# Layer 1's second expert table: gathered rows against one straight read with dense coefficient matrices

## The chip, the cores and the metric

The kernel runs on one core of one Trainium2 chip. The metric is the time on the device in microseconds (us), the median of several executions; less is better.

## The reference, cut to what matters

A two-layer decoder trunk on 256 tokens of 1024 features, all float32. Each layer has a mixer and then an expert feed-forward part (PEER). For every token each of 8 heads picks 16 out of 16,384 experts; an expert is a row of table `peer_u` (dotted with the token) and a row of table `peer_v` (added to the token, weighted).

```python
DEPTH = 2; SEQ = 256; D_MODEL = 1024; PEER_HEADS = 8; PEER_N_KEYS = 128
PEER_N_EXPERTS = PEER_N_KEYS * PEER_N_KEYS; PEER_TOPK = 16; TOKEN_CHUNK = 128
def one_chunk(xc):                                  # 128 tokens
    q = (xc @ w_query).reshape(C, PEER_HEADS, 2, PEER_KEY_DIM)
    s = jnp.einsum('chpd,hpnd->chpn', q, subkeys)
    s1, i1 = lax.top_k(s[:, :, 0], PEER_TOPK); s2, i2 = lax.top_k(s[:, :, 1], PEER_TOPK)
    cand = s1[..., :, None] + s2[..., None, :]      # 16 x 16 candidates
    top_s, top_c = lax.top_k(cand, PEER_TOPK)
    idx = i1[top_c // 16] * PEER_N_KEYS + i2[top_c % 16]
    gate = jax.nn.softmax(top_s, axis=-1)
    act = gelu(einsum('chkd,cd->chk', u_tbl[idx], xc))
    return einsum('chk,chkd->cd', gate * act, v_tbl[idx])
```

Layer 0's mixer is a short gated convolution, layer 1's is stick-breaking attention whose keys and values come from the stream after layer 0. One table of one layer is 16,384 rows of 4 KB, 67 MB. One gather fetches one row for each of 128 tokens, 0.52 MB.

## The kernel before, in words

The 256 tokens are two chunks of 128, one token to a partition. The experts are worked through in 32 steps: step `n` is one head of one chunk of one layer. Steps 0 to 7 are layer 0 chunk 0, 8 to 15 layer 0 chunk 1, 16 to 23 layer 1 chunk 0, 24 to 31 layer 1 chunk 1 (`STEPS` = 32). A step has two groups of 8 rows (`GROUP` = 8, `GROUPS` = 2). There is no scheduler: each engine's instructions are written out in order, and semaphores join them. Of each step:

- POOL (`gather_group`, L654) issues 8 gathers of `peer_u` into `u_row`, each when the dot on the same slot is done, and 8 of `peer_v` into `v_row`, each when the slot's last use is done; so 32 gathers a step, through one queue.
- DVE (`dot_group`, L1717) multiplies each `u_row` with the token and sums it into `dots`, 16 times a step; between the groups it runs `find_experts` (L1652 to L1686) for the next step, whose row numbers the next gathers need. It also makes the coefficients (`coefficients`, L1733 and L1736) and adds every eighth `v_row` itself (`add_row`, L1708).
- ACT (`weigh`) takes the gelu of a group's dots (L1266), and turns each coefficient column into a diagonal matrix (L1274); `gates` takes the exponentials of the softmax (L1258).
- PE (`combine`, L897) multiplies each diagonal matrix with its `v_row`, two halves of 512 columns, and accumulates into `sums` in PSUM: 14 matmuls a group. A float32 matmul stands in the trace as two MATMUL instructions, so a group is x28 there.

```python
for k in range(g * GROUP, min(end, g * GROUP + BY_PE)):
    pe.wait_ge(diag_ready, PE_ROWS * n + BY_PE * g + k % GROUP + 1)
    pe.wait_ge(v_landed[k % V_SLOTS], 16 * (GROUPS * n + g + 1))
    for half in range(2):
        last = nc.tensor.matmul(sums[:, half, :], diag[:, k % GROUP, :],
                                v_row[k % V_SLOTS][:, half * 512:(half + 1) * 512], ...)
    last.then_inc(v_used, 1)
```

The attention of a chunk is cut into 16 slots (`mixer_slot`), one behind each group of eight dots of the other chunk's steps: chunk 0's slots lie in steps 8 to 15, chunk 1's in steps 16 to 23. In an odd slot 3, 5, 7 and 9 DVE's `softplus` (L1779) waits for ACT's `logs` (L1296 to L1299), which waits for PE's logits and for the reads of projections that stand before it on ACT. SP loads the weights of the projections in blocks of 1 MB into a ring (`blocks`, L613). At the end, steps 30 and 31 have a tail of their own (`combine_tail`, L909 and L916, L1932), and a final norm writes the output: chunk 0's norm has been done in step 24, chunk 1's comes last (L1936 to L1955, L1527, L620).

Of the kernel before, what the change touches and what calls it, by code (L numbers as in the profile page):

```python
# [11 lines left out]
P = 128  # L30
# [5 lines left out]
COLS = 256  # L36
# [7 lines left out]
def trunk(nc, x, norm_mix, norm_ffn, conv_w_in, conv_kernel, conv_w_out, norm_kv, w_kv,  # L44
# [19 lines left out]
    TAIL_PE = (8, 9, 10, 12)  # L64
    TAIL_DVE = (11, 13, 14)
# [193 lines left out]
    fills_of_scoring(1, 3, 3)  # L259

# [129 lines left out]
    with ExitStack() as ctx:  # L390
# [6 lines left out]

        ident = sb("ident", [P, P])
# [13 lines left out]
        xT = sb("xT", [P, KT, T])  # L412
        stat = sb("stat", [P, 6, CH])
        wring = sb("wring", [P, W_RING, KT, COLS])
        wkept = sb("wkept", [P, W_KEPT, KT, COLS])
        subT = sb("subT", [P, 2 * HEADS, KEYS])
        scores = sb("scores", [P, NH, 2 * KEYS])
# [21 lines left out]
        diag = soft_diag[:, 0:GROUP * P].rearrange("p (j k) -> p j k", k=P)  # L439

        keyT = sb("keyT", [P, KT, T])
        value = sb("value", [P, CH, D])
# [20 lines left out]
        rows = sb("rows", [P, U_SLOTS + V_SLOTS, D])  # L463
# [20 lines left out]
        conv_halo = sb("conv_halo", [P, NB, 2, TAPS - 1])  # L484
# [53 lines left out]
        chunk_added = sem("chunk_added")  # L538
        out_done = sem("out_done")
# [47 lines left out]

        @block.sync
        def _(sp):  # L590
            sp.dma_start(h[:, 0, :], x[0, 0:P, :]).then_inc(x_loaded[0], 16)
            for m, (w, rows, col) in enumerate(blocks):
# [13 lines left out]
                else:  # L606
                    k, count = (0, KT) if rows == KT else rows
                    if m < HALVED:
# [5 lines left out]
                                 w.rearrange("(k p) n -> p k n", p=P)[:, k:k + count, col:col + n]).then_inc(w_landed[w_slot[m]], 16)  # L614
            sp.wait_ge(normed, normed_count("final", 0))
# [9 lines left out]
        def _(pool):  # L625
# [48 lines left out]
            def gather_group(n, g):  # L674
# [6 lines left out]
                for j in range(GROUP):  # L681
                    pool.wait_ge(dot_done, GROUP * (K - 1) + j + 1)
                    gather(u_row, j, u_table, n, g * GROUP + j, u_landed)
                for j in range(GROUP):
                    if j < BY_PE:
                        pool.wait_ge(v_used, BY_PE * (K - 1) + j + 1)
                    else:
                        pool.wait_ge(v_added, K)
                    gather(v_row, j, v_table, n, g * GROUP + j, v_landed)

            first_group()
            for K in range(1, GROUPS * STEPS):
                gather_group(K // GROUPS, K % GROUPS)

        @block.tensor
        def _(pe):
# [205 lines left out]
            def combine_tail(n):  # L903

                for i, k in enumerate(TAIL_PE):
                    pe.wait_ge(diag_ready, PE_ROWS * n + BY_PE + i + 1)
                    pe.wait_ge(v_landed[k % V_SLOTS], 16 * (GROUPS * n + 2))
                    for half in range(2):
                        last = nc.tensor.matmul(sums[:, half, :], diag[:, k % GROUP, :],  # L909
                                                v_row[k % V_SLOTS][:, half * 512:(half + 1) * 512],  # L910
                                                start=False, stop=(half == 0 and k == TAIL_PE[-1]), skip_group_check=True)
                    last.then_inc(v_used, 1)
                k = TOPK - 1
                pe.wait_ge(diag_ready, PE_ROWS * n + BY_PE + len(TAIL_PE) + 1)
                pe.wait_ge(v_landed[k % V_SLOTS], 16 * (GROUPS * n + 2))
                nc.tensor.matmul(sums[:, 1, :], diag[:, k % GROUP, :], v_row[k % V_SLOTS][:, 512:D],  # L916
                                 start=False, stop=True, skip_group_check=True).then_inc(v_used, 1)

            def combine_pair(i):
                for b in range(2):  # L920
                    for g in range(GROUPS):
                        combine(2 * i + b, b, g)
# [244 lines left out]
            for c in range(CH):  # L1167
                for t in range(SLOTS):
# [3 lines left out]
                    combine(n, n % 2, t % GROUPS)  # L1172
                    mixer_slot(c, t)
            first = (STEPS - HEADS) // 2
            combine(2 * first, 0, 0)
            query_pair(1, 2)
            combine(2 * first, 0, 1)
            score_pair(1, 2)
            query_pair(1, 3)
            combine(2 * first + 1, 1, 0)  # L1180
            score_pair(1, 3)
            combine(2 * first + 1, 1, 1)
            for i in range(first + 1, STEPS // 2 - 1):
                combine_pair(i)
            for g in range(GROUPS):
                combine(STEPS - 2, 0, g)
            combine(STEPS - 1, 1, 0)
            combine_tail(STEPS - 1)
# [4 lines left out]
        def _(act):  # L1193
# [67 lines left out]
            def weigh(n, b, g, part=None):  # L1261

                js = range(GROUP) if part is None else range(part * GROUP // 2, (part + 1) * GROUP // 2)
                ks = slice(g * GROUP + js.start, g * GROUP + js.stop)
                act.wait_ge(dot_done, TOPK * n + ks.stop)
                nc.scalar.activation(gelu[b][:, ks], dots[b][:, ks], ACT.Gelu).then_inc(gelu_done, 1)  # L1266
                act.wait_ge(coef_ready, GROUPS * n + g + 1 + (part or 0))
                for j in js:
                    k = g * GROUP + j
                    if k not in TAIL_PE + (TOPK - 1,) if part is not None else j == BY_PE:  # L1270
                        continue
# [4 lines left out]
            def weigh_pair(i, last=False):  # L1276
                for b in range(2):
                    n = 2 * i + b
                    weigh(n, b, 0)
                    if not (last and b == 1):  # L1280
                        gates(n + 1, 1 - b)
                    if last and b == 1:
# [698 lines left out]
```

## Time and profile before

| | |
|---|---|
| time, median of 3 runs | 1686.02 us |
| lowest, highest | 1676.65, 1687.81 us |
| profiled execution: span from first to last instruction | 1692.9 us |
| profiled execution: its own time | not given apart from the span |
| instructions | 15069 |
| moved by DMA | 607.65 MB, of it 536.94 MB by the gathers |

The span is taken on the traced execution, and it is 6.9 us above the median of the untraced ones. Times inside the trace are microseconds from the first instruction. A row of the timeline gives start, duration, engine, line, operation, output<-input, shape and count, and in brackets the idle time of the engine before it and what ended it.

### The profile page before, as it was taken

The numbers are of one execution on the slowest core, as the hardware profiler recorded it, in microseconds if no ns is written. First come the engines' busy times: TensorE is split into PE (matmuls) and PEld (weight loads), VectorE is DVE, ScalarE is ACT, GpSimd is POOL, SyncE is SP. The second block draws the span as 40 slices with busy tenths as digits, with TensorE's granted clock in tenths as the row PEclk, the third lists the DMA queues.
The fourth block names the chain that finished last, engine by engine and source line by source line (L and its number), as shares of the span: only waits on it lengthen the run. The fifth ranks groups of instructions, "written<-read, shape, count | busy, mean of one in ns | idle before, by whom it ended". The sixth has DMA issues, their size and how long they took to land.

```text
span 1692.9 us, 15069 instructions
## 1 busy us (share of the span) xinstructions
PE 1329.8 (79%) x4882; PEld 773.2 (46%) x4882; DVE 1035.3 (61%) x2464; ACT 367.4 (22%) x843; POOL 985.1 (58%) x1038
## 2 busy tenths in 40 slices
PE   9989788597767897858877797889887888565666
PEld 8976544254334564323443455545354443222222
DVE  3446476476665656746777734466767763776664
ACT  1111222111212222322312122232222211211111
POOL 0045466566665565646566564365667657566664
PEclk9989899798877898978988798889988978777887
DMA  9579999999998999999999999799999989899997
GB/s 333 178 298 349 352 342 356 380 355 387 394 364 326 334 394 406 403 405 404 403 406 375 360 348 403 272 359 363 355 406 392 353 323 374 328 361 379 373 379 285
DMA packets 197711, 607.65 MB, mean 359 GB/s; under 512 B 17596, under 2 KB 50436, under 8 KB 197636
## 3 DMA queue, kind: packets, MB, share of 16 engines
q0 software_dynamic: 147456, 536.94, 82.9%
q1 hardware_dynamic: 50048, 69.73, 11.8%
q8 instruction: 40, 0.66, 0.2%
q14 instruction: 35, 0.29, 0.0%
q10 hardware_dynamic: 132, 0.04, 0.0%
HBM read 605.59 MB, written 1.05 MB: 358 GB/s over the span
## 4 chain that ended last, share of the span: by engine, by line
PE 40%; issue 15%; POOL 13%; DMA 12%; DVE 11%; another core or an unknown queue 6%; ACT 2%; SPq 1%; POOLq 0%; DVEq 0%; ACTq 0%
PE sums L897 23%; POOL rows L654 13%; PE banks L754 8%; DVE rows L1717 6%; DMA rows<-in_peer_u,expert 5%; PE banks L771 5%; DMA rows<-in_peer_v,expert 4%; DMA wring<-in_attn_w_q 1%; DVE h L1708 1%; PE banks L812 1%; PE sums L763 1%; DMA h<-in_x 1%; ACT soft_diag L1274 1%; SPq L613 0%
## 5 line engine op out<-in xcount | busy, mean ns | idle before, releaser
L897 PE MATMUL sums<-rows,soft_diag 128*128 128x512 f32 x1764 | 856.8, 646 | 225.4 <-issue 118.5
L654 POOL DMA_INDIRECT rows<-in_peer_v,expert x512 | 495.8, 968 | 458.9 <-PE sums L897 248.5
L1717 DVE SCALAR_TENSOR_TENSOR rows<-rows,xn_near 128x1024 f32<-128x1024 f32 x512 | 604.0, 1217 | 235.0 <-DMA rows<-in_peer_u,expert 164.0
L897 PEld LDWEIGHTS sums<-rows,soft_diag 128*128 128x128 f32 x1764 | 362.0, 209 | 693.7 <-issue 592.5
L654 POOL DMA_INDIRECT rows<-in_peer_u,expert x512 | 487.1, 951 | 235.6 <-issue 148.2
L1274 ACT ACTIVATE soft_diag<-ident,coef 128x128 f32<-128x128 f32 x446 | 139.2, 389 | 52.3 <-issue 21.3
L1266 ACT ACTIVATE gelu<-dots 128x8 f32<-128x8 f32 (+1 forms) x65 | 13.5, 207 | 573.8 <-DVE rows L1717 375.5
L754 PE MATMUL banks<-xT,wring 128*128 128x128 f32 x512 | 68.1, 287 | 29.8 <-issue 26.0
L1779 DVE SCALAR_TENSOR_TENSOR soft_diag<-banks,soft_diag 128x512 f32<-128x512 f32 (+1 forms) x8 | 7.7, 958 | 125.2 <-ACT soft_diag L1299 119.0
L1708 DVE SCALAR_TENSOR_TENSOR h<-rows,coef,h 128x1024 f32<-128x1024 f32 x63 | 80.7, 1280 | 0.0
L754 PEld LDWEIGHTS banks<-xT,wring 128*128 128x128 f32 x512 | 64.5, 202 | 34.9 <-issue 34.8
L1210 ACT ACTIVATE scores<-banks 128x256 f32<-128x256 f32 (+1 forms) x38 | 18.1, 479 | 192.1 <-remote 67.2
L1266 ACT ACT_TABLE_LOAD x41 | 52.6, 1283 | 0.7
L754 PE MATMUL banks<-xT,rows 128*128 128x128 f32 x448 | 51.4, 276 | 1.5 <-issue 1.0
L754 PEld LDWEIGHTS banks<-xT,rows 128*128 128x128 f32 x448 | 50.5, 192 | 2.3 <-issue 1.4
L754 PE MATMUL banks<-xT,wkept 128*128 128x128 f32 x256 | 36.9, 296 | 18.5 <-issue 18.5
L754 PEld LDWEIGHTS banks<-xT,wkept 128*128 128x128 f32 x256 | 34.5, 209 | 21.8 <-issue 21.8
L1717 DVE DVE_READ_ACCUMULATOR rows<-rows,xn_near 128x1 f32 x512 | 41.9, 82 | 0.0
L1258 ACT ACT_TABLE_LOAD x31 | 39.8, 1283 | 0.5
L771 PE MATMUL banks<-xT,wring 128*128 128x128 f32 x256 | 34.6, 295 | 5.7 <-issue 5.7
L771 PE MATMUL banks<-gain_ffnT,wring 128*128 128x128 f32 x256 | 34.3, 296 | 3.8 <-issue 2.8
L771 PEld LDWEIGHTS banks<-xT,wring 128*128 128x128 f32 x256 | 33.2, 208 | 8.1 <-issue 7.9
(220 smaller groups left out, 1008.2 us busy)
## 6 DMA issues: line engine op xcount, KB each, us to landing
wring<-in_w_kv SPq DMA_DIRECT2D x14, 1024.0 KB
rows<-in_peer_u,expert POOLq DMA_INDIRECT x512
rows<-in_peer_v,expert POOLq DMA_INDIRECT x512
wkept<-in_peer_w_query SPq DMA_DIRECT2D x8, 1024.0 KB
rows<-in_conv_w_in SPq DMA_DIRECT2D x7, 1024.0 KB, 11.9
wring<-in_peer_w_query SPq DMA_DIRECT2D x7, 1024.0 KB
wring<-in_attn_w_q SPq DMA_DIRECT2D x7, 1024.0 KB
wkept<-in_conv_w_out SPq DMA_DIRECT2D x4, 1024.0 KB
```

What stands on the lines that cost most here:

```text
L654: nc.gpsimd.indirect_dma_start(row[j], None, table, bass.IndirectOffsetOnAxis(ap=expert[n % 2][:, k:k + 1], axis=0)).then_inc(landed[j], 16)
L754: last = nc.tensor.matmul(bank[:, s * tokens:(s + 1) * tokens], w[:, k, s * P:(s + 1) * P], xt[:, k, :], start=(k == 0), stop=(k == KT - 1))
L763: last = nc.tensor.matmul(bank, xt[:, k, :], w[:, k, :], start=(k == 0), stop=(k == KT - 1))
L771: last = nc.tensor.matmul(bank[:, s * P:(s + 1) * P], w[:, k, s * P:(s + 1) * P], xt[:, kh * KT // 2 + k, :], start=(kh == 0 and k == 0 an ...
L812: last = nc.tensor.matmul(bank, headT[c][:, 2 * j + k, :], w[:, k, half * 512:(half + 1) * 512], start=(j == 0 and k == 0), stop=(j == NB ...
L897: last = nc.tensor.matmul(sums[:, half, :], diag[:, k % GROUP, :], v_row[k % V_SLOTS][:, half * 512:(half + 1) * 512], start=(first and k ...
L1210: nc.scalar.activation(dst, view(banks[:, fills[n][1], :]), ACT.Copy, scale=scale).then_inc(bank_read["act"], 1)
L1258: nc.scalar.activation(gate[b][:], top[b][:], ACT.Exp, bias=negmax[:, b:b + 1], accum_out=gate_sum[:, b:b + 1]).then_inc(gate_done, 1)
L1266: nc.scalar.activation(gelu[b][:, ks], dots[b][:, ks], ACT.Gelu).then_inc(gelu_done, 1)
L1274: nc.scalar.activation(diag[:, j, :], ident[:], ACT.Copy, scale=coef[b][:, k:k + 1]).then_inc(diag_ready, 1)
L1708: nc.vector.scalar_tensor_tensor(out=h[:, chunk, :], in0=v_row[BY_PE], scalar=coef[b][:, g * GROUP + BY_PE:(g + 1) * GROUP], in1=h[:, chun ...
L1717: nc.vector.scalar_tensor_tensor(out=u_row[j], in0=u_row[j], scalar=1.0, in1=xn_near[:, :, :].rearrange("p a d -> p (a d)"), op0=ALU.mult, ...
```

## The change

Layer 0 (steps 0 to 15) is left as it is. In layer 1:

- The `peer_v` gathers, the diagonal matrices, `combine`, `add_row`, `coefficients`, `gates` and `weigh` of steps 16 to 31 go. POOL issues `peer_u` gathers alone. DVE writes the picked key pairs, the best scores and the dots of all 8 heads of a chunk into a tile `picks` (128 x 8 x 128), and the softmax and the gelu are taken once for a chunk (`shift_tops`, `raise_tops`, `share_gates`, `gelu_of_dots`, `make_weights`).
- For each chunk a dense matrix `dense[c]` (128 x 128 x 128, 64 KB a partition) is built: for each token the sum over its 128 (head, pick) pairs of one-hot(key 2) x coefficient x one-hot(key 1), one matmul of 128x128 for each token. Four tokens are a quad, 32 quads a chunk.
- For chunk 0 PE spreads the pairs by two matmuls of 512 columns for each side (`take_apart`), ACT makes the one-hots out of them (Abs, Relu, scale), PE multiplies (`build`), ACT reads the bank into `dense`. This stands behind the attention, beside steps 24 to 31.
- For chunk 1 the pairs are transposed, DVE makes the one-hots (ACT a third of one side), PE multiplies, ACT reads. This stands behind the last dot.
- Then `expand`: the layer's `peer_v` is loaded straight, 64 loads of 1 MB on SP's queue through a ring of 4, and each of its 128 blocks of 128 rows is multiplied with `dense[0]` and with `dense[1]`, two halves each. `ALONE` is (0, 0), so that every load serves both chunks, and the loop begins behind the last dot and the last read into `dense`.
- Chunk 0's final norm moves behind the expansion as well.

```diff
+    DENSE = LAYERS // 2 * NH
+    QUAD = 4
+    QUADS = P // QUAD
+    V_PAIRS = KEYS // 2
+    V_RING = 4
+    ALONE = (0, 0)
...
+            for m, (pair, _) in enumerate(v_loads):
+                if m == 0:
+                    wait_filled(sp, "queries", 1, HEADS // 2 - 1)
+                if m >= V_RING:
+                    sp.wait_ge(pair_used, m - V_RING + 1)
+                sp.dma_start(v_blocks[:, m % V_RING], v_of_layer[:, 2 * pair:2 * pair + 2, :]).then_inc(pair_landed[m % V_RING], 16)
...
                     gather(u_row, j, u_table, n, g * GROUP + j, u_landed)
+                if n >= DENSE:
+                    return
                 for j in range(GROUP):
...
+            def take_apart(g):
+                for side in range(2):
+                    bank = take("apart", side, g)
+                    at = bank.rearrange("p (t k) -> p t k", k=KEYS)
+                    nc.tensor.matmul(at, picks[0][:, side, :],
+                                     ident[:, QUAD * g:QUAD * g + QUAD].unsqueeze(2).to_broadcast([P, QUAD, KEYS]), start=True, stop=False)
+                    nc.tensor.matmul(at, ident[:, 0:1].to_broadcast([P, P]),
+                                     picks[0][:, 7, :].unsqueeze(1).to_broadcast([P, QUAD, KEYS]),
+                                     start=False, stop=True).then_inc(bank_done, 1)
...
+            def expand(m):
+                pair, chunks = v_loads[m]
+                pe.wait_ge(pair_landed[m % V_RING], 16 * (m // V_RING + 1))
+                for c in chunks:
...
+                    for i, half in order:
+                        last = nc.tensor.matmul(sums_of(c, half), dense[c][:, 2 * pair + i, :], v_blocks[:, m % V_RING, i, half * 512:(half + 1) * 512],
+                                                start=(begins and i == 0), stop=(ends and i == 1), skip_group_check=True)
...
+            for m in range(2, PAIRS_OF_HEADS):
+                query_pair(1, m)
+                score_pair(1, m)
+            transpose_coefs(0)
+            pe.wait_ge(counted, 1)
+            for g in range(QUADS + 1):
+                if g < QUADS:
+                    take_apart(g)
+                if g:
+                    build(0, g - 1)
...
+            for g in range(QUADS):
+                build(1, g)
...
+            wait_read(pe, "dense", 1, QUADS - 1)
+            pe.wait_ge(dot_done, TOPK * STEPS)
+            while m < len(v_loads):
+                expand(m)
+                m += 1
...
+            def one_hots_made(g):
...
+                    made = nc.scalar.activation(flat_at, flat_at, ACT.Relu, scale=-1.0, bias=1.0)
...
+                for t in range(QUAD):
+                    scaled_one = nc.scalar.activation(at[:, 0, t, :], at[:, 0, t, :], ACT.Copy, scale=xn[:, QUAD * g + t:QUAD * g + t + 1])
...
+            for n in range(DENSE + HEADS, STEPS):
+                dense_step(n, n + 1 - NH, ("scoring", 1, (n + 1 - DENSE - HEADS) // 2))
+                dot_group(n, n % 2, 1)
+            make_weights(1)
+            wait_read(dve, "pickT")
+            dve.wait_ge(counted, 2)
+            wait_read(dve, "coefT", 1)
+            for g in range(QUADS):
+                one_hots(g)
+            dve.wait_ge(sums_done[0], 2)
+            nc.vector.tensor_tensor(h[:, 0, :], sums[:, :, :].rearrange("p a d -> p (a d)"), h[:, 0, :], ALU.add).then_inc(sums_added, 1)
             norm_stream("final", 0)
```

PE's order of instructions at the end of the kernel before, from the last part of the attention on (`rows,soft_diag` is a `v_row` with its diagonal matrix):

```order
L897 MATMUL sums<-rows,soft_diag 128x512 x14
L771 MATMUL banks<-gain_ffnT,wkept 128x128 x32
L897 MATMUL sums<-rows,soft_diag 128x512 x14
L802 MATMUL banks<-subT,scores 128x128 x4
L771 MATMUL banks<-gain_ffnT,wkept 128x128 x32
L897 MATMUL sums<-rows,soft_diag 128x512 x14
L802 MATMUL banks<-subT,scores 128x128 x4
L897 MATMUL sums<-rows,soft_diag 128x512 x168
L909 MATMUL sums<-rows,soft_diag 128x512 x8
```

The same place in the changed program, up to the second quad of chunk 0's dense matrix (`picks_49` is `picks[0]`):

```order
L847 MATMUL banks<-gain_ffnT,wkept 128x128 x32
L878 MATMUL banks<-subT,scores 128x128 x4
L1012 MATMUL banks<-ident,picks_49 128x128
L984 MATMUL banks<-ident,picks_49 128x512
L986 MATMUL banks<-picks_49,ident 128x512
L984 MATMUL banks<-ident,picks_49 128x512
L986 MATMUL banks<-picks_49,ident 128x512
...
L1005 MATMUL banks<-soft_diag 128x128 x4
```

The `combine` groups between the projections are gone, and what PE has beside steps 24 to 31 is the building of `dense[0]`. The last instructions on PE are now these (`dense_51`, `dense_52` are `dense[0]`, `dense[1]`):

```order
L1034 MATMUL sums<-v_blocks,dense_51 128x512 x4
L1034 MATMUL xn_near<-v_blocks,dense_52 128x512 x4
L1034 MATMUL sums<-v_blocks,dense_51 128x512 x4
L1034 MATMUL xn_near<-v_blocks,dense_52 128x512 x4
```

Nothing stands between them: 512 such matmuls are one run. DVE at the step from the last dots into the end, changed program (`picks_50` is `picks[1]`):

```order
L1902 SCALAR_TENSOR_TENSOR rows,picks_50<-rows,xn_near 128x1024 x8
L1964 TENSOR_REDUCE coef<-picks_50 128x8
L1965 RECIPROCAL coef<-coef 128x8
L1966 TENSOR_TENSOR picks_50<-picks_50,coef 128x128
L1902 SCALAR_TENSOR_TENSOR rows,picks_50<-rows,xn_near 128x1024 x8
L1971 TENSOR_TENSOR picks_50<-picks_50 128x128
L2002 TENSOR_TENSOR soft_diag<-picks_50,xn 128x512
L2007 TENSOR_SCALAR soft_diag<-picks_50,xn 128x128 x4
```

Before, the eights of dots had an `add_row` (L1708) in their middle and `coefficients` (L1736) behind them; both are gone, and the one-hots of chunk 1 follow the last dots.

## Rows read from the trace of the kernel before

**Rows 1.** The page: the span, busy times of the engines.
```profile
span 1692.9 us, 15069 instructions
PE 1329.8 (79%) x4882; PEld 773.2 (46%) x4882; DVE 1035.3 (61%) x2464; ACT 367.4 (22%) x843; POOL 985.1 (58%) x1038
```
**Rows 2.** Costliest groups: busy time, mean ns of one, idle before and its releaser.
```profile
L897 PE MATMUL sums<-rows,soft_diag 128*128 128x512 f32 x1764 | 856.8, 646 | 225.4 <-issue 118.5
L1717 DVE SCALAR_TENSOR_TENSOR rows<-rows,xn_near 128x1024 f32<-128x1024 f32 x512 | 604.0, 1217 | 235.0 <-DMA rows<-in_peer_u,expert 164.0
L1708 DVE SCALAR_TENSOR_TENSOR h<-rows,coef,h 128x1024 f32<-128x1024 f32 x63 | 80.7, 1280 | 0.0
```
**Rows 3.** Stretches: length, busy PE, PEld, DVE, ACT, POOL, PEclk, DMA, GB/s.
```profile
0.00:100.00 100.00, 96.84 (x752) 91.03 (x753) 45.06 (x139) 12.15 (x32) 13.71 (x26) 1.00 0.82 271
892.20:1328.70 436.50, 364.66 (x1300) 210.38 (x1299) 268.90 (x619) 108.03 (x221) 253.49 (x266) 0.88 0.96 361
1328.70:1674.10 345.40, 233.82 (x565) 108.44 (x566) 220.90 (x515) 62.73 (x160) 231.57 (x239) 0.81 0.94 362
1281.50:1293.70 12.20, 12.20 (x29) 5.33 (x30) 5.48 (x26) 4.48 (x12) 7.16 (x8) 1.00 1.03 409
1584.80:1599.70 14.90, 14.88 (x28) 6.20 (x28) 6.13 (x10) 1.72 (x6) 10.58 (x12) 0.82 1.03 409
```
**Rows 4.** POOL's timeline, two gathers in a row.
```profile
1457.93 0.94 POOL L654 DMA_INDIRECT rows<-in_peer_u,expert  x1 [0.30 <-issue]
1459.17 0.94 POOL L654 DMA_INDIRECT rows<-in_peer_u,expert  x1 [0.30 <-issue]
```
**Rows 5.** DVE's timeline: first dot of step 16; first groups of steps 24, 31 done.
```profile
892.19 1.22 DVE L1717 SCALAR_TENSOR_TENSOR rows<-rows,xn_near 128x1024 f32<-128x1024 f32 x1 [6.53 <-issue]
1328.65 0.16 DVE L1733 RECIPROCAL gate_inv<-gate_sum 128x1 f32<-128x1 f32 x1 [0.39 <-ACT gelu L1266]
1651.31 0.16 DVE L1733 RECIPROCAL gate_inv<-gate_sum 128x1 f32<-128x1 f32 x1 [0.27 <-ACT gelu L1266]
```
**Rows 6.** DVE's timeline, step 27: the search for experts, then dots.
```profile
1472.71 0.48 DVE L1652 MAX8 side_v<-scores 128x8 f32<-128x128 f32 x2
...
1480.75 0.37 DVE L1686 TENSOR_SCALAR expert<-expert_f 128x16 uint32<-128x16 f32 x1
...
1490.50 1.21 DVE L1717 SCALAR_TENSOR_TENSOR rows<-rows,xn_near 128x1024 f32<-128x1024 f32 x1
...
1491.64 1.21 DVE L1717 SCALAR_TENSOR_TENSOR rows<-rows,xn_near 128x1024 f32<-128x1024 f32 x1
```
**Rows 7.** Who waited for whom from 908 to 1330: total, times, longest.
```profile
DVE soft_diag L1779 <- ACT soft_diag L1299: 79.7, 4, 30.2
```
**Rows 8.** The chain that ended last: one group of `combine`, start and length.
```profile
1263.72 12.02 PE sums L897 x28
```
**Rows 9.** Groups by form: what comes nearest to the building of `dense`.
```profile
L1210 ACT ACTIVATE scores<-banks 128x512 f32<-128x512 f32 x18 | 10.7, 595 | 142.9 <-PE banks L802 49.5 <-PE banks L771 46.2 <-remote 36.2
L1678 DVE TENSOR_TENSOR find<-digit,iota 128x512 f32<-128x512 uint32 x31 | 21.5, 694 | 14.4 <-DVE digit L1677 7.8 <-remote 5.5 <-issue 0.5
L1852 DVE TENSOR_SCALAR keyT<-soft_diag,vecs 128x128 f32<-128x128 f32 x16 | 3.9, 295 | 0.1
L754 PE MATMUL banks<-xT,wring 128*128 128x128 f32 x512 | 68.1, 287 | 29.8 <-issue 26.0 <-DMA wring<-in_attn_w_q 3.8
```
**Rows 10.** ACT's and DVE's timelines: small operations back to back.
```profile
1396.06 0.98 ACT L1274 ACTIVATE soft_diag<-ident,coef 128x128 f32<-128x128 f32 x3 [0.29 <-DVE coef L1736]
...
109.80 0.48 DVE L1852 TENSOR_SCALAR keyT<-soft_diag,vecs 128x128 f32<-128x128 f32 x2
```
**Rows 11.** The end of the timeline: last matmul, last addition, last store.
```profile
1684.53 1.10 PE L916 MATMUL sums<-rows,soft_diag 128*128 128x512 f32 x2 [1.41 <-DMA rows<-in_peer_v,expert]
...
1685.28 1.29 DVE L1936 TENSOR_TENSOR h<-sums,h 128x512 f32<-128x512 f32 x2
...
1689.39 0.99 SPq L620 DMA_DIRECT2D out_stream<-xn  x2
```

More of the change, by code:

```diff
@@ L901, in combine @@
                     last.then_inc(v_used, 1)
[L903 to L917, printed above, removed]
@@ new lines, in build @@
+            def build(c, g):
+                if c == 0:
+                    pe.wait_ge(hot_by_act[0], g + 1)
+                    pe.wait_ge(hot_by_act[1], g + 1)
+                else:
+                    pe.wait_ge(hot_by_dve[0], g + 1)
+                    done_by_act = sum(built_by_act(i) for i in range(g + 1))
+                    if built_by_act(g):
+                        pe.wait_ge(hot_by_act[1], QUADS + done_by_act)
+                    else:
+                        pe.wait_ge(hot_by_dve[1], g + 1 - done_by_act)
+                bank = take("dense", c, g)
+                at = hot[:, (QUADS * c + g) % HOT]
+                for t in range(QUAD):
+                    last = nc.tensor.matmul(bank[:, t * KEYS:(t + 1) * KEYS], at[:, 1, t, :], at[:, 0, t, :], start=True, stop=True)
+                last.then_inc(bank_done, 1)
@@ new lines, in transpose_coefs, with transpose_picks @@
+            def transpose_coefs(c):
+                pe.wait_ge(weights_made, c + 1)
+                bank = take("coefT", c)
+                nc.tensor.transpose(bank[:, 0:P], picks[c][:, 6, :], ident[:]).then_inc(bank_done, 1)
+            def transpose_picks():
+                pe.wait_ge(expert_ready, STEPS + 1)
+                bank = take("pickT")
+                for side in range(2):
+                    last = nc.tensor.transpose(bank[:, side * P:(side + 1) * P], picks[1][:, side, :], ident[:])
+                last.then_inc(bank_done, 1)
@@ L1274, in weigh, with mark @@
                     nc.scalar.activation(diag[:, j, :], ident[:], ACT.Copy, scale=coef[b][:, k:k + 1]).then_inc(diag_ready, 1)
[L1276 to L1282, printed above, removed]
-                        for part in range(2):
-                            weigh(n, b, 1, part)
-                    else:
-                        weigh(n, b, 1)
+            def mark(ins):
+                ins.then_inc(act_step, 1)
+                steps[0] += 1
+                return steps[0]
```

383 lines of the change are left out of this document (264 added, 119 removed).

## The prediction

> **What bounds the kernel now.** I read in this order: the page for the whole, the stretches for the two halves of layer 1, the timelines for single paces, the waits, and the groups by form for prices. "Execution" means the profiled one.
>
> PE is busy for 1329.8 of 1692.9 us, DVE for 1035.3, POOL for 985.1 [rows 1]. That average doesn't say what bounds layer 1. Step 16's first dot starts at 892.2, the last dot of step 31 is over at 1674.1 [rows 3, 5]. The first groups of steps 24 and 31 end at 1328.65 and 1651.31 [rows 5]: 322.7 / 7 = 46.1 us for a step without attention. In that stretch DMA is busy for 0.94 of the time [rows 3], and a gather's start follows the one before by 1459.17 - 1457.93 = 1.24 us on POOL [rows 4]. 32 gathers are 39.7 us of issuing, and 32 x 0.524 MB at the 409 GB/s of a full stretch [rows 3] are 41 us of transfer. So gathers bound these steps, from two sides at once. PE needs 2 x 12.02 = 24.0 us of the 46.1 [rows 8], DVE some 30. In the attention's stretch steps take (1328.7 - 892.2) / 8 = 54.6 us, with four waits of DVE for ACT's logarithms, 79.7 us together [rows 7].
>
> PE works at two clocks, 2.4 GHz where the granted clock is 1.00 and 1.2 GHz where it is lower for a part: a group of `combine` takes 12.2 us at 1.00 behind busy work, and 14.9 us at a mean of 0.82 behind idle time [rows 3].
>
> **What is removed.** 256 gathers of `peer_v` (134 MB), 448 `combine` matmuls less the few of the tail, the diagonals, some 31 additions of rows at 1.28 us [rows 2], and the coefficients of steps 16 to 31. What is late next is DVE. A step of it is 16 dots at 1491.64 - 1490.50 = 1.14 us, 18.3 us, and a search from 1472.71 to 1481.12, 8.4 us [rows 6]: 26.7 us, and I take 27.0 with small gaps. The gathers left cost 16 x 1.24 = 19.8 us of POOL and 16 x 0.524 / 0.409 = 20.5 us of DMA, both below 27. The first gather of a group is issued once the first dot of the group before is done, 8 us before its row is needed; the trace has no gather without others in front of it, so how far 8 us suffice stays open (rival A), and I expect few waits for rows.
>
> *Attention half, steps 16 to 23.* Eight steps are 216 us. DVE's work for the attention comes out of the stretch: 268.9 us busy [rows 3], less 16 additions of rows (20.5), less 5 for coefficients, less 21 because a dot is counted with 1.217 us and its accumulator read but follows at 1.14, plus some 14 of gaps inside the searches, is 236; less 8 x 26.7 = 214 leaves 22 us. The change of chunk (copy of the token, `add_chunk`) is 4. The logarithms' chain stays: projections, logits, ACT's three passes. PE no longer puts 12 us of `combine` into each slot, and ACT no longer waits for dots, but DVE arrives some 3 us earlier in each slot. I take half of the 79.7, 40 us; its bounds are 0 and 110 (all of it, plus what DVE arrives earlier). Sum 282 us, so step 23 ends at 892 + 282 = 1174, against about 1320 in the execution.
>
> *Second half, steps 24 to 31.* 7 x 27.0 + 18.3 (the last has no search) + 4 = 211 us: the last dot ends at 1385, against 1674.1. That is the gain: 289 us.
>
> **What is added.** *Chunk 0's matrix*, beside steps 24 to 31. For each quad ACT has two reads of 512 columns, a third into `dense`, two passes of 512 (0.595 each by the nearest form [rows 9], some 0.55 back to back), four of 128 at 0.98 / 3 = 0.33 [rows 10], and three waits of 0.3 [rows 10]: 5.0 us. PE has four matmuls of 512 columns at 0.86 and four of 128 columns at 0.22, 4.3 us. 32 quads are 160 us. They begin some 20 us behind step 23 (two query projections stand ahead) and so end near 1355, 30 us before the last dot. Cost nothing; cover: DVE's eight steps. Without cover: a quad of 7 us would hold DVE up by about 35 us at `share_gates(1)`, since ACT's exponentials for chunk 1 stand behind the quads. A gain below zero is excluded, as nothing else waits for them.
>
> *Chunk 1's matrix*, behind the last dot, with no cover at all. About 3 us for gelu, product, transpose and read. Then for each quad DVE has four products of 128 columns at 0.24 [rows 10] and in two of three quads a comparison of 512 at 0.69 [rows 9], 1.4 us; ACT has a read of 512 with its wait, 0.9, and in one of three quads 2.2 more, 1.6 us; PE 0.9 to 1.8 us by the clock. The slowest sets the pace: 1.7 us, 54 us for 32. Bounds: 40 us (every price back to back) and 90 us (the mean prices of rows 9, one stage after another). I take 57 with the 3: 1442. SP's four loads that the ring holds have landed long before; DMA is idle here.
>
> *Expansion.* 128 blocks x 2 chunks x 2 halves = 512 matmuls of 512 columns, the very form of `combine`. A group of 14 takes 12.02 us [rows 8], 0.859 each: 512 x 0.859 = 440 us. This is PE without a pause, as in the first 100 us, where the clock is 1.00 at 96.84 us busy [rows 3]; 2 us for the start at the lower clock. The loads need 1.05 MB / 0.409 = 2.6 us each for 6.9 us of PE, so they are hidden: PE ends at 1884. Its bounds are narrow, 437 to 450.
>
> A rule of the Trainium skill speaks against this price (TensorE: Matmul & The Clock Gate, section "Back-to-back issue gap"): matmuls of 512 columns stream one column a cycle, about 216 ns alone and 131 ns in a sustained stream. By the rule 512 matmuls would be 110 us, or less. What the rows show is two instructions of 429 ns for each float32 matmul, so the trace doesn't agree with it for this type, and the sum goes by the row.
>
> *End.* In the execution 1692.9 - 1685.6 = 7.3 us lie behind the last matmul [rows 11]. Now chunk 0's addition, squares, norm (about 6.5 us from 3.4 us before the last matmul) and store (4.5) stand ahead of chunk 1's scaling, because both use `xn`: 12.5 us. Sum: span 1896.5.
>
> **The sum.** 892 unchanged + 282 + 211 + 57 + 442 + 12.5 = 1896.5 us against the span of 1692.9: +204. The execution's span is 6.9 us over the median of the runs, and I take the same off: 1890 us. The gain of 289 is real, but PE's work of layer 1, which lay under the gathers, now stands behind the dots: 496 us of matrix and expansion that nothing covers.
>
> **Rivals.**
> *A. Dots don't speed up as said.* If a group's rows arrive later than they are needed, or the attention's chain keeps its full 79.7 us and more, steps stay at 30 to 33 us and the stretch ends 60 to 110 us later: 1950 to 2000, middle 1975. For it: of 235.0 us idle before dots 164.0 are waits for rows [rows 2], and POOL's pace of 1.24 is slower than DVE's of 1.14 within a run of 16 dots. Against: the search gives POOL 8.4 us in every step to catch up.
> *B. Matrices not hidden.* Quads of chunk 0 at 7 us and of chunk 1 at 2.8: 35 + 35 us more, 1960. For it: PSUM banks and one-hot slots are few, so stages may run in turn. Against: each engine's own sum is 5 and 1.6 us.
> *C. Expansion at the table's pace (the other side).* If a matmul of the expansion took under 2.6 / 8 = 0.32 us, the loads would set the pace: 64 x 2.6 = 167 us, and the span would be 1896 - 440 + 167 = 1623, 1616 as a median, faster than before. The place is `expand`, and the point from which it decides is (1693 - 1442 - 12.5) / 512 = 0.47 us for a matmul. For it speaks that 67 MB less move in all; against it 0.859 us for the same form in a group at the full clock [rows 8]. The Trainium skill's rule above (TensorE: Matmul & The Clock Gate) is this case.
> *D. Lower clock.* If PE ran the expansion at 1.2 GHz in part as in the stretch at 0.82, at 14.9 / 12.02 of the price, it would be 545 us: 1995. Against it: the lower clock stands behind idle time in the rows, and here PE doesn't idle.
> That the change doesn't take away the gathers is excluded: POOL's order has only `peer_u` there.
>
> **How the numbers follow.** Forecast 0.77, A 0.09, B 0.09, C 0.02, D 0.03. The forecast's own span of error: attention's waits -40 to +70, steps -3 to +25, chunk 1's matrix -14 to +33, end and median +-6; not all at once, so 1845 to 1950. The range for 8 in 10 takes in the nearer half of A and B: 1845 to 1970. A measurement of this kernel tells about 1% from no change; faster by more than that is C, 0.02, within it 0.01, slower 0.97.
>
> **What would show it.** POOL's row for `peer_v` falls to x256. Dots of steps 24 to 31 follow each other at 27 us a step. L1034 stands with 1024 instructions and 440 us busy at a clock near 1.00, with hardly a wait for a load. Between the last dot and the first L1034 lie 50 to 60 us. DMA's busy share falls below 0.5 in the last quarter. The prediction is wrong if L1034 takes far from 440 us, if DVE's steps stay above 30 us, or if the gap before the expansion is near 100 us.

## The result, and the profile after

The changed kernel takes 1949.68 us in the median of 4 runs (1939.97 to 1955.45), the kernel before 1686.91 on the same chip. The ratio is 1.158, with a 95% interval of 1.1508 to 1.1652. The forecast was 1890 us with a range of 1845 to 1970: the sign and the range hold, the number is 60 us too low.

The page of the profiled execution (1947.86 us) is to be laid beside [rows 1] and [rows 2]. It gives the span and the busy times, then groups with their busy time, mean ns of one, idle time before and its releaser. PE is TensorE, DVE is VectorE, ACT is ScalarE, POOL is GpSimd; PEld is TensorE loading its weights.

```profile
span 1945.7 us, 16625 instructions
PE 1566.6 (81%) x5792; PEld 916.1 (47%) x5792; DVE 1028.2 (53%) x2527; ACT 403.1 (21%) x899; POOL 737.1 (38%) x784
L1902 DVE SCALAR_TENSOR_TENSOR rows<-rows,xn_near 128x1024 f32<-128x1024 f32 x512 | 599.3, 1217 | 137.8 <-DMA rows<-in_peer_u,expert 108.5
L973 PE MATMUL sums<-rows,soft_diag 128*128 128x512 f32 x896 | 448.4, 658 | 96.2 <-issue 55.0
L722 POOL DMA_INDIRECT rows<-in_peer_v,expert x256 | 250.5, 979 | 223.3 <-PE sums L973 119.6
L2164 DVE TENSOR_TENSOR h<-sums,h 128x1024 f32<-128x1024 f32 x1 | 1.2, 1225 | 438.2 <-PE sums L1034 438.2
L1034 PE MATMUL sums<-v_blocks,dense 128*128 128x512 f32 x512 | 230.3, 592 | 0.7 <-ACT dense L1339 0.7
L1034 PE MATMUL xn_near<-v_blocks,dense 128*128 128x512 f32 x512 | 230.2, 592 | 0.0
v_blocks<-in_peer_v SPq DMA_DIRECT2D x64, 1024.0 KB, 4.9
```

Half of the gathers of `peer_v` are gone (x256), idle time before dots fell from 235.0 us [rows 2] to 137.8, and DVE has one wait of 438.2 us for TensorE at L1034. The expansion's 1024 instructions have almost no idle time before them, and a load lands 4.9 us after its issue: loads don't bound it.

The stretches, to be laid beside [rows 3] (length, then busy PE, PEld, DVE, ACT, POOL, granted clock, DMA share, GB/s):

```profile
892.00:1180.00 288.00, 165.77 (x848) 131.51 (x848) 223.31 (x543) 40.70 (x55) 114.07 (x123) 0.74 0.77 282
1250.00:1400.00 150.00, 107.24 (x317) 54.49 (x317) 132.86 (x326) 77.20 (x179) 77.13 (x82) 0.85 0.76 287
1450.00:1500.00 50.00, 40.73 (x265) 33.89 (x265) 43.58 (x143) 35.38 (x78) 0.00 (x0) 0.97 0.00 1
1500.00:1600.00 100.00, 100.00 (x235) 44.27 (x234) 0.00 (x0) 0.00 (x0) 0.00 (x0) 1.00 0.43 148
```

From 1500 us on TensorE alone works, wholly busy at a granted clock of 1.00 (2.4 GHz), and DMA stands at 0.43. For some 440 us the machine does one thing.

The borders of the stages come from timelines (start, length, operation, idle time before). DVE's copy of the token opens step 24, L1869 ends a search, L1964 is in `share_gates`:

```profile
1182.40 1.23 DVE L1885 COPY xn_near<-xn 128x1024 f32<-128x1024 f32 x1
...
1296.89 0.18 DVE L1869 SCALAR_TENSOR_TENSOR expert_f<-picks 128x16 f32<-128x16 f32 x1
...
1326.37 0.17 DVE L1869 SCALAR_TENSOR_TENSOR expert_f<-picks 128x16 f32<-128x16 f32 x1
...
1435.60 0.29 DVE L1964 TENSOR_REDUCE coef<-picks 128x8 f32<-128x128 f32 x1 [31.36 <-ACT picks L1411]
...
1445.62 0.08 DVE L1902 DVE_READ_ACCUMULATOR rows<-rows,xn_near 128x1 f32 x1
```

And TensorE's last matmuls, with the last stage behind them:

```profile
1933.76 1.45 PE L1034 MATMUL xn_near<-v_blocks,dense 128*128 128x512 f32 x3
...
1936.89 1.28 DVE L2169 TENSOR_TENSOR h<-xn_near,h 128x512 f32<-128x512 f32 x2
```

Read as stages, in us of the span:

| stage | forecast | measured | difference |
|---|---|---|---|
| to the end of step 23 | 1174 | 1182 | +8 |
| steps 24 to 31 | 211 | 263 | +52 |
| chunk 1's matrix (first L1034 at 1495.5) | 57 | 50 | -7 |
| expansion | 442 | 440 | -2 |
| end | 12.5 | 10.5 | -2 |

The row of step 23 hides something. Step 16's first dot starts at 885.15 us, not at the 892 that the forecast left unchanged, so steps 16 to 23 themselves took 1182.4 - 885.2 = 297 us instead of 282:

```profile
885.15 1.22 DVE L1902 SCALAR_TENSOR_TENSOR rows<-rows,xn_near 128x1024 f32<-128x1024 f32 x1 [8.02 <-DMA rows<-in_peer_u,expert]
```

The differences of the table sum up to 49 of the 60 us. The other 11 lie in the step from span to median: the span of before was 6.9 us over its median and I took that off; the span after is 4.0 us below its own.

So the stage that was mis-sized most is steps 24 to 31. DVE's waits from 1183 to 1446 (total, times, longest) say by what:

```profile
DVE coef L1964 <- ACT picks L1411: 31.4, 1, 31.4
DVE picks L1853 <- remote: 16.6, 6, 3.1
DVE rows L1902 <- DMA rows<-in_peer_u,expert: 8.0, 6, 2.2
```

These are 56 us, and 263 - 56 = 207, near the 211 of the forecast. The first wait is for chunk 1's exponentials, which stand behind chunk 0's 32 quads on ScalarE. The second is a wait whose releaser the profile doesn't know (`remote`). It stands in six of the seven searches, always before L1853, 1.9 us in step 24 and 2.6 to 3.2 us in the other five, and it makes a step 1326.37 - 1296.89 = 29.5 us long instead of 27. I call such waits holes. ScalarE and TensorE have holes too, longer ones, and close to DVE's in time. From their timelines and DVE's around 1290 us:

```profile
1281.75 0.60 ACT L1428 ACTIVATE soft_diag<-banks 128x512 f32<-128x512 f32 x1 [0.82 <-PE banks L986]
1289.39 0.60 ACT L1428 ACTIVATE soft_diag<-banks 128x512 f32<-128x512 f32 x1 [7.05 <-remote]
...
1283.36 1.02 PE L986 MATMUL banks<-picks,ident 128*128 128x512 f32 x2
1290.04 1.22 PE L984 MATMUL banks<-ident,picks 128*128 128x512 f32 x1 [5.66 <-issue]
...
1288.64 0.40 DVE L1849 TENSOR_TENSOR find<-side_v 128x256 f32<-128x256 f32 x1
1292.19 0.43 DVE L1853 MAX8 picks<-find 128x8 f32<-128x256 f32 x1 [3.15 <-remote]
```

Three engines stand still within ten microseconds, and the profile names none of them as what another waits for. In this stretch the gathers fill the transfer engines:

```profile
1282.00:1292.00 10.00, 4.09 (x9) 1.61 (x8) 6.97 (x25) 0.94 (x2) 5.64 (x6) 0.86 1.02 411
```

### The profile page after: what moved, and what is told of

Same layout as the page of the kernel before. It is cut to its first block, busy times and chain, and to the rows that moved or that the text cites. A ratio compares the mean times of both kernels' runs of the same rounds, so it can differ in the third digit from the quotient of the medians.

```text
span 1945.7 us, 16625 instructions
## 1 busy us (share of the span) xinstructions
PE 1566.6 (81%) x5792; PEld 916.1 (47%) x5792; DVE 1028.2 (53%) x2527; ACT 403.1 (21%) x899; POOL 737.1 (38%) x784
## 4 chain that ended last, share of the span: by engine, by line
PE 54%; DVE 12%; issue 9%; DMA 9%; another core or an unknown queue 7%; ACT 5%; POOL 4%; SPq 1%; DVEq 0%; ACTq 0%; POOLq 0%
PE sums L973 12%; PE sums L1034 11%; PE xn_near L1034 11%; DMA rows<-in_peer_v,expert 5%; PE banks L830 5%; POOL rows L722 4%; DVE rows L1902 4%; PE banks L847 3%; PE banks L984 2%; PE banks L986 2%; DMA rows<-in_peer_u,expert 2%; PE banks L1005 2%; DVE soft_diag L2007 2%; PE banks L856 1%
## 5 line engine op out<-in xcount | busy, mean ns | idle before, releaser
L1902 DVE SCALAR_TENSOR_TENSOR rows<-rows,xn_near 128x1024 f32<-128x1024 f32 x512 | 599.3, 1217 | 137.8 <-DMA rows<-in_peer_u,expert 108.5
L973 PE MATMUL sums<-rows,soft_diag 128*128 128x512 f32 x896 | 448.4, 658 | 96.2 <-issue 55.0
L973 PEld LDWEIGHTS sums<-rows,soft_diag 128*128 128x128 f32 x896 | 187.2, 213 | 338.7 <-issue 303.0
L722 POOL DMA_INDIRECT rows<-in_peer_v,expert x256 | 250.5, 979 | 223.3 <-PE sums L973 119.6
L2164 DVE TENSOR_TENSOR h<-sums,h 128x1024 f32<-128x1024 f32 x1 | 1.2, 1225 | 438.2 <-PE sums L1034 438.2
L1034 PE MATMUL sums<-v_blocks,dense 128*128 128x512 f32 x512 | 230.3, 592 | 0.7 <-ACT dense L1339 0.7
L1034 PE MATMUL xn_near<-v_blocks,dense 128*128 128x512 f32 x512 | 230.2, 592 | 0.0
L1034 PEld LDWEIGHTS sums<-v_blocks,dense 128*128 128x128 f32 x512 | 97.2, 190 | 122.9 <-issue 122.0
L1034 PEld LDWEIGHTS xn_near<-v_blocks,dense 128*128 128x128 f32 x512 | 97.3, 190 | 122.5 <-issue 122.5
L984 PE MATMUL banks<-ident,picks 128*128 128x512 f32 x128 | 76.9, 686 | 35.9 <-issue 28.5
L1005 PE MATMUL banks<-soft_diag 128*128 128x128 f32 x512 | 76.5, 300 | 30.5 <-ACT soft_diag L1443 19.0
L986 PE MATMUL banks<-picks,ident 128*128 128x512 f32 x128 | 72.4, 650 | 0.0
```

The costliest lines, as they stand in the source:

```text
L722: nc.gpsimd.indirect_dma_start(row[j], None, table, bass.IndirectOffsetOnAxis(ap=expert[n % 2][:, k:k + 1], axis=0)).then_inc(landed[j], 16)
L984: nc.tensor.matmul(at, picks[0][:, side, :], ident[:, QUAD * g:QUAD * g + QUAD].unsqueeze(2).to_broadcast([P, QUAD, KEYS]), start=True, st ...
L986: nc.tensor.matmul(at, ident[:, 0:1].to_broadcast([P, P]), picks[0][:, 7, :].unsqueeze(1).to_broadcast([P, QUAD, KEYS]), start=False, stop ...
L1005: last = nc.tensor.matmul(bank[:, t * KEYS:(t + 1) * KEYS], at[:, 1, t, :], at[:, 0, t, :], start=True, stop=True)
L1034: last = nc.tensor.matmul(sums_of(c, half), dense[c][:, 2 * pair + i, :], v_blocks[:, m % V_RING, i, half * 512:(half + 1) * 512], start=( ...
L1902: nc.vector.scalar_tensor_tensor(out=u_row[j], in0=u_row[j], scalar=1.0, in1=xn_near[:, :, :].rearrange("p a d -> p (a d)"), op0=ALU.mult, ...
```

## The experiments

The theory for the large term: TensorE's float32 passes set the expansion's 440 us, and nothing else. Its rival: loads, or a late stage behind the sums. For the mis-sized term there were three candidates: the gathers' traffic, the many short instructions of chunk 0's matrix, and the order on ScalarE. e1, e3, e4 and e5 ran on one chip and e6 to e9 on another, beside the kernel before, whose medians there were 1687.55 and 1686.62 us. e1, e3, e4 and e9 are one run each. The start of step 24 alone lies anywhere between 1164 and 1182 us over the profiled executions, so I read them by the length of their stages more than by their whole times. Steps 24 to 31 took 263.3 us in the changed kernel, and 272.6, 273.4 and 267.5 us in e1, e5 and e7, which are alike in these steps.

**e1_one_chunk.** The expansion is made for chunk 0 alone, with all loads; chunk 1's sums are left out but for the last four matmuls.

```diff
                 for c in chunks:
...
+                    if c == 1 and not ends:
+                        continue
+                    begins = begins or c == 1
```

> The changed kernel with the expansion cut to chunk 0: all 64 loads stay, and of chunk 1's 256 matmuls only the last four are made, so chunk 1's sums are left out. Theory (PE sets the pace of the expansion, 0.859 us a matmul): 252 x 0.859 = 216 us less, near 1730 us, L1034 still without waits, since 3.4 us of PE a load are above the 2.6 us that a load takes at full rate. Rival (the loads set the pace): no change, near 1948 us.

Measured: 1738.05 us, one run. The groups of the expansion alone, from 1510 to 1720 us:

```profile
L1037 PE MATMUL sums<-v_blocks,dense 128*128 128x512 f32 x491 | 210.9, 592 | 0.0
```

491 instructions are 210.9 us of busy time, 0.430 us each, without idle time. Half of the passes take half of the time: from the first L1037 at 1501.8 to the end of the span are 234 us, against 450 behind the first L1034 in the changed kernel: 216 us less, as expected. The loads stayed and cost nothing. The theory holds.

**e3_no_gathers.** No u gathers in steps 24 to 31, and no wait of the dots for them; the dots multiply what lies in the buffers, so that layer 1's second chunk is not the sum asked for.

```diff
+                if n >= DENSE + HEADS:
+                    return
                 for j in range(GROUP):
                     pool.wait_ge(dot_done, GROUP * (K - 1) + j + 1)
                     gather(u_row, ...)
```

> The changed kernel with no peer_u gathers in steps 24 to 31; the dots there run over what the slots hold, so chunk 1's dots are left out. Theory (in these steps ACT, PE and DVE lose time once a step because the gathers' burst delays the fetching of their instructions): the 2 to 3 us before L1853 and the 5 to 8 us on ACT and PE in each step go, a quad of chunk 0's matrix takes 4.4 us everywhere as in the trace's first quads (6.9 us on average in the changed kernel), so the matrix is ready some 75 us sooner, DVE's 31 us before L1964 go, and steps take 27 us: near 1890 us. Rival (the quads are slow by their own chain and by the clock): quads stay at 6 to 7 us, DVE waits even longer at L1964, and the time stays within 10 us of 1948.

Measured: 1886.1 us, one run, 64 less. From the copy at step 24 to the last dot it is now 206.0 us instead of 263.3. DVE's timeline, the ends of two searches and the first instruction of `share_gates(1)`:

```profile
1302.46 0.18 DVE L1871 SCALAR_TENSOR_TENSOR expert_f<-picks 128x16 f32<-128x16 f32 x1
...
1328.79 0.17 DVE L1871 SCALAR_TENSOR_TENSOR expert_f<-picks 128x16 f32<-128x16 f32 x1
...
1373.86 0.28 DVE L1969 TENSOR_REDUCE coef<-picks 128x8 f32<-128x128 f32 x1
```

A step is 26.3 us, and there is no wait for the exponentials. The quads are quick as well. ScalarE's reads for them, two for a quad, with the first and the last start:

```profile
L1430 ACT ACTIVATE soft_diag<-banks x64: 574/597/598, 1201.1 to 1336.1; 128x512 f32<-128x512 f32 x64
```

1336.1 - 1201.1 = 135.0 us over 31 quads is 4.35 us each; the changed kernel has 1215.7 to 1428.1 in this row, 6.85 us. The clock can't be the reason: it was 0.83 from 1250 to 1400 us here, 0.85 there. The gathers are needed for the holes.

**e4_no_matrix0.** Chunk 0's matrix isn't made, both chunks are multiplied by chunk 1's; chunk 0's sums are then not those asked for.

```diff
-            for g in range(QUADS + 1):
-                if g < QUADS:
-                    take_apart(g)
-                if g:
-                    build(0, g - 1)
...
-                        ... dense[c][:, 2 * pair + i, :] ...
+                        ... dense[1][:, 2 * pair + i, :] ...
```

> The changed kernel without chunk 0's matrix: its 32 quads are left out on PE and ACT, and the expansion uses chunk 1's matrix for both chunks. Theory (the matrix of chunk 0 was not hidden, and costs what DVE waits for it at L1964): 31 us less, near 1916 us, with L1853 still 2 to 3 us late in each step, since the gathers are all there. Rival (ACT's and PE's many short instructions are what delays the others): the waits before L1853 go too, 18 us more, near 1898 us. A third (the matrix is hidden after all, the wait at L1964 is for the dots): no change.

Measured: 1901.23 us, one run, 48 less. Steps 24 to 31 take 219.8 us. The wait for the exponentials is gone with the quads. That the holes go too was the rival's forecast (1898 us), and it is right. DVE's waits from 1180 to 1399:

```profile
DVE rows L1883 <- DMA rows<-in_peer_u,expert: 5.5, 4, 1.5
DVE rows L1883 <- issue: 3.2, 1, 3.2
DVE picks L1834 <- remote: 1.9, 1, 1.9
```

One hole of 1.9 us stands where six were, though the gathers run on at a DMA share of 0.82 from 1250 to 1400. So the gathers are not enough either: the holes need both.

**e9_half_gathers.** Of the gathers in steps 24 to 31 every second one is left out, with the wait of its dot, so that half of the dots multiply an old row.

```diff
                 for j in range(GROUP):
+                    if n >= DENSE + HEADS and j % 2:
+                        continue
                     pool.wait_ge(dot_done, GROUP * (K - 1) + j + 1)
```

> Of layer 1's u gathers in steps 24 to 31 every second one is left out (the output is then not the sum asked for); half the bytes and half the gathers remain. Without any gathers the kernel took 1886.1 us. Theory (stalls come only where the queued gathers fill the transfer engines for many us on end): with half of the bytes the queue runs empty between rows, the stalls of 2 to 3 us before MAX8 and of 5 to 8 us on ScalarE and TensorE go almost wholly, and the time is near 1890 to 1900 us. Rival (each gather costs its own share of delay): half of the 64 us remains, near 1918 us.

Measured: 1878.99 us, one run, 71 less, of which 57 us are in this stage and 11 us came of an earlier start of step 24. Steps 24 to 31 take 206.1 us, as without any gather, and this is DVE's only wait in them:

```profile
DVE picks L1976 <- ACT picks L1419: 0.4, 1, 0.4
```

The stretch from 1250 to 1400, where DMA's share fell from 0.76 to 0.45:

```profile
1250.00:1400.00 150.00, 99.79 (x422) 61.09 (x422) 146.96 (x368) 95.83 (x222) 34.97 (x38) 0.84 0.45 136
```

ScalarE gets through 222 instructions instead of 179 and TensorE through 422 instead of 317. Half of the traffic takes away all of the loss, not half of it: a cost for each gather is ruled out. What counts is how full the transfers are or how long they stay full; no run separates the two.

**e6_exp_early.** Chunk 1's exponentials stand behind quad 27 on ScalarE.

```diff
                 if g < QUADS:
                     one_hots_made(g)
-            raise_tops(1)
+                if g == 28:
+                    raise_tops(1)
```

> Only the place of chunk 1's exponentials in ScalarE's order changes: they stand behind the reading of quad 27 of chunk 0's matrix instead of behind quad 31. Theory (the matrix itself is the gate): VectorE's wait of 31.4 us at share_gates(1) shrinks, the last dots end near 1432 instead of 1445.6, but chunk 1's one-hots need the places of chunk 0's last quads, which come free near 1435, so only about 13 us are saved: 1937 us. Rival (the wait for the exponentials alone is the loss): all 31 us come back, 1919 us.

Measured: 1937.64 us (1926.32 to 1957.12, 4 runs), ratio 1.1448, interval 1.1356 to 1.154. The median is 12 us lower, which is what my theory said, but the interval overlaps that of the changed kernel, so these runs don't secure a gain. The rival's 1919 us lie below every run. In the profiled executions steps 24 to 31 take 252.9 us, 10 less, but from the last dot to the end it is 507.6 us instead of 500.0. DVE's timeline behind the last dot shows what took it back:

```profile
1429.55 0.08 DVE L1903 DVE_READ_ACCUMULATOR rows<-rows,xn_near 128x1 f32 x1
1437.36 0.29 DVE L1972 TENSOR_TENSOR picks<-picks 128x128 f32<-128x128 f32 x1 [7.73 <-ACT picks L1417]
```

The gelu (L1417) stands behind the same quads. Between these two executions the move is worth 3 us; 6 more are steps up to 23 that ran quicker, which the edit doesn't touch. The three other kernels with the old order took 4 to 10 us longer in steps 24 to 31 than the changed kernel, so one execution can't tell 3 us from 13. What is shown is that far less than the 31 us of the wait comes back: the matrix itself is the gate.

**e7_alone8.** Eight of the 64 loads serve chunk 0 alone, between the quads of chunk 1's matrix, and are read a second time for chunk 1.

```diff
-    ALONE = (0, 0)
+    ALONE = (0, 8)
```

> Eight of the 64 loads are used for chunk 0 alone, between the quads of chunk 1's matrix, and read a second time for chunk 1. Theory (TensorE's passes set the expansion and it has gaps in the matrix stretch): 8 x 4 multiplications = 32 x 0.859 = 27.5 us move out of the 440 us; the matrix stretch (49.9 us, of which TensorE has some 16 us to spare) grows by about 11 us; 16 us are saved, 1934 us. Rival (TensorE has no room there, or the eight more megabytes cost their time): no change, 1950 us.

Measured: 1937.55 us (1926.3 to 1951.29, 4 runs), ratio 1.1513, interval 1.1432 to 1.1594: against the changed kernel unclear. In the profiled execution the last dot is over at 1440.1 and the span at 1924.1, 484 us later, where the changed kernel needs 500: the 16 us of the theory, seen in one execution and not secured by the medians.

**e5_f32r.** Both operands of the expansion are float32r, and the loads go through POOL's queue, behind the last gather.

```diff
-                        ... matmul(sums_of(c, half), dense[c][:, 2 * pair + i, :], v_blocks[...],
+                        ... matmul(sums_of(c, half), dense[c][:, 2 * pair + i, :].bitcast(mybir.dt.float32r),
+                                   v_blocks[...].bitcast(mybir.dt.float32r),
```

Measured: 1674.93 us (1665.9 to 1690.76, 10 runs), ratio 0.9939, interval 0.99 to 0.9978, so 0.6% faster than the kernel before. TensorE's timeline in the expansion:

```profile
1560.87 1.19 PE L1034 MATMUL sums<-v_blocks,dense 128*128 128x512 f32 x4 [0.44 <-DMA v_blocks<-in_peer_v]
1561.90 1.08 PE L1034 MATMUL xn_near<-v_blocks,dense 128*128 128x512 f32 x4
1563.40 1.19 PE L1034 MATMUL sums<-v_blocks,dense 128*128 128x512 f32 x4 [0.43 <-DMA v_blocks<-in_peer_v]
```

Four matmuls follow in 1561.90 - 1560.87 = 1.03 us, 0.26 us each and in one instruction, instead of 0.859 in two. A load's eight matmuls repeat every 1563.40 - 1560.87 = 2.53 us, with a wait for the load in each: now the loads set the pace. The rows of the stretch 1530 to 1600 and of DVE's wait for the sums:

```profile
1530.00:1600.00 70.00, 57.68 (x219) 39.05 (x220) 0.00 (x0) 0.00 (x0) 19.98 (x28) 1.00 1.18 407
L2164 DVE TENSOR_TENSOR h<-sums,h 128x1024 f32<-128x1024 f32 x1 | 1.2, 1224 | 164.4 <-PE sums L1034 164.4
```

438 us became 164. The float32 passes of the expansion were the price of the whole change. What float32r does to the accuracy no run here measured.

**e8_f32r_early.** Both edits together.

> Both changes together: the expansion's operands as float32r and chunk 1's exponentials behind quad 27. Theory: the float32r kernel took 1674.9 us here with a wait of 48.1 us at share_gates(1); the earlier exponentials give about 13 us of it back, the rest is chunk 0's matrix itself: 1662 us, a ratio of 0.986 to the kernel before. Rival: the expansion is bound by its loads, which start their stream when the last dots are done, and nothing or little comes of it: 1675 us.

Measured: 1674.41 us (1666.83 to 1690.21, 12 runs), ratio 0.9936, interval 0.9901 to 0.9971: nothing on top of e5. The theory's ratio of 0.986 lies outside the interval. Steps 24 to 31 fell from 273.4 to 252.1 us, the part behind the last dot rose from 226.5 to 238.4 (the gelu's wait of 7.7 us, and sums that took 168.9 instead of 164.4), and the part up to step 24 was 18 us longer in this execution. My 13 us did not show here; the rival had the time right, but its reason (loads) explains only the 4.5.

## Why the prediction was right or wrong

**The sign and the frame: right.** The gathers went, and the steps became short; the expansion stands uncovered behind the last dot. "512 x 0.859 = 440 us" came out at 439.7, and e1 halves it. The granted clock was 1.00 as read from busy stretches of before. The Trainium skill (FP8 and Floating Point Precision, section "TensorE Precision Notes") says that true float32 goes through the array in four passes and that the reduced form truncates its operands. The runs agree in the main, with 0.859 us against 0.26, a factor of 3.3. No run shows what is truncated. That the range holds is in part luck: step 16 began 7 us early and chunk 1's matrix was 7 us shorter than I took it, and these hide 14 us of the misses below.

**Steps 24 to 31: wrong by 52 us.** Two sentences of the forecast failed. The first: "32 quads are 160 us [...] and so end near 1355 [...]. Cost nothing; cover: DVE's eight steps." Free of traffic the quads take 4.35 us (e3), even less than my 5.0; beside the gathers they take 6.85, the cover ended first, and DVE stood for 31.4 us. I had priced just this, "a quad of 7 us would hold DVE up by about 35 us", and put it aside because each engine's own sum was 5 us. In e1, e5 and e7 the same wait is 43.9, 48.1 and 36.7 us. The quads also began 1215.7 - 1182.4 = 33 us behind the copy that ends step 23, not 20, and "nothing else waits for them" was wrong too: the gelu stands behind them as well (e6). The second: "I take 27.0 with small gaps" for a step. It is 26.3 without holes (e3, e9) and 29.5 with them. Both failed at one place: prices were added engine by engine, and holes that come only when full transfers and the matrix's short instructions run together were put at nothing, though the trace of before has waits with an unknown releaser too (5.4, 3.8 and 1.1 us on DVE between 1328 and 1674). With the 56 us of waits the stage's own work was 207, so the sum of its instructions was right.

**Steps 16 to 23: 15 us too short, within its bounds.** Only 8 us show in the table, because step 16 began 7 us early. Over the nine profiled executions that are alike up to there the stage took 286 to 297 us. I took 40 us for the waits for the logarithms. DVE's waits from 892 to 1183 show 22.4, and others that the sum had at nothing, the search's wait for its scores above all:

```profile
DVE soft_diag L2017 <- ACT soft_diag L1474: 22.4, 3, 11.9
DVE side_v L1836 <- ACT scores L1339: 18.3, 2, 10.6
DVE h L1911 <- PE sums L973: 9.0, 1, 9.0
```

No experiment was made here.

**Chunk 1's matrix: 7 us too long.** No gather is in flight there (DMA at 0.00), and a quad takes near 1.5 us instead of 1.7. DVE is the busiest (43.6 of 50 us), where the forecast had ScalarE's 1.6 us ahead of DVE's 1.4.

**Rivals.** B was right in its first half (35 us for chunk 0's matrix) and wrong in its second. A was right in its price for a step of 24 to 31 at 30 us (29.5 measured), but not in its reason: waits for rows are 8.0 us in 6. C named the point from which the loads would decide, 0.47 us a matmul, with 167 us for the expansion; e5, at 0.26 us, went past it and had 164. In float32 it was excluded by the row. D did not occur.

**From span to median: 11 us.** I carried over a difference of 6.9 us between one execution and a median as if it belonged to the kernel. It was chance. The scatter of step 24's start, 18 us, is larger than that.

## What to carry to other kernels

Replacing gathers by a dense product trades transfer time, which lies under other work, against TensorE passes, which may not: price the passes in the operands' type, and ask what still runs beside them. Work that is "hidden" beside full transfers needs a margin: here quads of short instructions on ScalarE and TensorE took 1.6 times their own pace (6.85 us against 4.35), and their end gated the next stage. Where one late stage holds several followers (exponentials, gelu, one-hot places), moving one of them ahead gives little (e6, e8); shorten the stage.

## What was not expected of the hardware

With DMA at a share of 0.76 in the mean and 1.02 in bursts (411 GB/s from 1282 to 1292 us), and many short instructions on TensorE and ScalarE, engines stood still for 2 to 3 us (DVE), 5 to 8 us (ScalarE) and 3 to 6 us (TensorE) in nearly every step, with no releaser that the profile knows. With half of the gathers, or none, or no matrix beside them, nearly all of it was gone. A reading that comes to mind is that the instructions themselves arrive late through the same transfer engines. The profile of the changed kernel shows such queues from 1250 to 1400 us (packets, MB, share of 16 engines):

```profile
q8 instruction: 3, 0.05, 0.1%
q14 instruction: 5, 0.04, 0.1%
```

Without chunk 0's matrix only two packets of q14 are left in this stretch, and without the gathers all eight are there but no hole. The times of the packets speak against the reading, though. If a late packet held an engine, one should land before the engine goes on. The queues' page from 1268 to 1294 us, which takes in the holes shown above, has the gathers alone:

```profile
DMA packets 2292, 8.37 MB, mean 322 GB/s; under 512 B 250, under 2 KB 250, under 8 KB 2292
q0 software_dynamic: 2292, 8.37, 86.2%
```

It is the same for 1254 to 1263, 1310 to 1321, 1326 to 1368, 1369 to 1381 and 1401 to 1411 us. Of ScalarE's seven holes of 4 us and more between 1225 and 1430 us, six lie in such stretches without any instruction packet. DVE's holes always stand before the same instruction of a step, while the packets come at uneven distances. The Trainium skill (Runtime: NRT & Kernel Launch, section "Instruction fetch mechanics") says that each sequencer fetches its next page by its own DMA queue and that the cost is mostly hidden. By that rule late instructions cause no holes, and the trace agrees as far as its packets show. So the holes need full transfers and the matrix's instructions together (e3, e4, e9), but what the engines wait for in them stays open.
